# Attention heads in pairs, and the place of the bias masks, in a two-layer hybrid step

### Which function is being tuned?

```python
def blocked_attention(q, k, v, scale):
    ...
        s = jnp.einsum('bqhd,bkhd->bhqk', qblk, k).astype(jnp.float32) * scale
        p = jax.nn.softmax(s, axis=-1).astype(v.dtype)
        return jnp.einsum('bhqk,bkhd->bqhd', p, v)

def neighbourhood_attention(q, k, v, k_ctx, v_ctx, rpb):
    ...
    s_win = jnp.einsum('brjqhd,brjkhd->brjhqk', qb, kg).astype(jnp.float32) * scale + bias[None]
    s_win = jnp.where(jnp.asarray(valid)[None, None, :, None], s_win, NEG_INF)
    s_ctx = jnp.einsum('brjqhd,bchd->brjhqc', qb, k_ctx).astype(jnp.float32) * scale
    p = jax.nn.softmax(jnp.concatenate([s_win, s_ctx], axis=-1), axis=-1).astype(v.dtype)
    ...

def adaln(cvec, w, b):
    m = jax.nn.silu(cvec) @ w + b
    return [t[:, None, :] for t in jnp.split(m, 6, axis=-1)]
```

### What was edited?

Heads go in pairs: 24 pairs instead of 48 heads, two score banks per pair (four in all), one maximum over both heads, two exponentials, one scaling per head, turning into two banks, one copy of both, and the values of the two heads issued block by block into two column groups of one bank. The loop turns pair i-2 and multiplies pair i-3. Chunks are placed every 1.32 pairs in a bank of their own; layer 1's chunks 0 to 3 come last, and their turning into columns follows the last pair. The masks are made between the roots of unit 5 and unit 6. The loads of the first three Hyena weight chunks, into the ring behind the first mixture of experts, now wait for every expert slot that they overlap.

```diff
-        at_head = {int(2.6 * n) + 1: c for n, c in enumerate(chunks[2:])}
+        at_pair = {int(1.32 * n) + 1: c for n, c in enumerate(chunks[2:])}
+        pairs = [(kind, t, hd) for kind in range(2) for t in range(T) for hd in range(0, NH, 2)]
 # TensorE
+                    for r in range(2):
+                        o = open_(pe, "S", 2 * i + r, [("expd", i)], 2 * (i % 2) + r)
...
+                        last = mm(o[:, 0:k1 - k0], q, k)
+                    sig("psum_S").by(last, i)
...
+                    for r in range(2):
+                        o = open_(pe, "PT", 2 * i + r, [("PT", i)], 4 + r)
+                        for b in range(nkeys(pairs[i][1])):
+                            last = pe.transpose(o[:, b * P:(b + 1) * P], PB[i % 2][:, r, b, :], ident)
+                    sig("psum_PT").by(last, i)
...
                     for b in range(n):
+                        for r in range(2):
+                            last = mm(o[64 * r:64 * r + 64, 0:P],
+                                      V[:, 0 if t == 0 else 1 + b, kind * 512 + (hd + r) * 64:kind * 512 + (hd + r) * 64 + 64],
+                                      PTS[i % 2][:, r, b, :], b == 0, b == n - 1)
...
-                for i in range(NU + 2):
+                for i in range(NU + 3):
                     if i < NU:
                         scores(i)
-                    if 1 <= i <= NU:
-                        turn_probs(i - 1)
-                    if i >= 2:
-                        values(i - 2)
-                    if i in at_head:
-                        ada(*at_head[i])
-                    if i - 1 in at_head and at_head[i - 1] in sub0:
-                        turn_row(*at_head[i - 1])
+                    if 2 <= i <= NU + 1:
+                        turn_probs(i - 2)
+                    if i >= 3:
+                        values(i - 3)
+                    if i in at_pair:
+                        ada(*at_pair[i], 7)
+                for n in range(4):
+                    turn_row(1, n)
 # VectorE: maximum of pair i first, then the scaling of pair i-1
+                            link(tt(o[:, :, 0:DEC], o[:, :, 0:DEC], bias[:, t - 1, hd:hd + 2].rearrange("p h r c -> p h (r c)"), ALU.add))
+                        c = negmax[:, 2 * (i % 4):2 * (i % 4) + 2]
+                        link(dve.reduce_max(c, o[:, :, 0:n], AX))
...
+                    if i >= 1:
...
+                        for r in range(2):
+                            pb = PB[j % 2][:, r, 0:n, :]
+                            ins = dve.tensor_scalar(pb, pb, c[:, r:r + 1], None, ALU.mult)
+                        sig("prob").by(ins, j)
 # ScalarE
+                        for r in range(2):
+                            c = 2 * (i % 4) + r
+                            ins = act.activation(PB[i % 2][:, r, 0:n, :].rearrange("p b k -> p (b k)"), ps[:, 2 * (i % 2) + r, 0:n * P], ACT.Exp,
+                                                 bias=negmax[:, c:c + 1], scale=MLA_SCALE if kind == 0 else 1.0, accum_out=rsum[:, c:c + 1])
+                        sig("expd").by(ins, i)
...
+                        o = ps[:, 4:6, 0:n * P].rearrange("p r (b k) -> p r b k", b=n)
+                        sig("PT").by(act.activation(PTS[j % 2][:, :, 0:n, :], o, ACT.Copy), j)
 # GpSimd
-                for n in range(len(units)):
+                def unit_power(n):
                     sig("hms").at(pool, n)
                     power(hrs[:, n % 2, :], hms[:, n % 2, :], 8, "hrs", n)
+                for n in range(6):
+                    unit_power(n)
                 pool.wait_ge(in_bias, 16)
                 for hf in range(2):
...
                     sig("bias").at(pool, hf)
+                for n in range(6, len(units)):
+                    unit_power(n)
 # SyncE
-                for i, k in enumerate(items1[:3]):
-                    sp.wait_ge(down_free[i], NE // 4)
+                for k in items1[:3]:
+                    o = number[k] % 3 * MSLOT
+                    for s in range(o // ESLOT, (o + MSLOT - 1) // ESLOT + 1):
+                        sp.wait_ge(down_free[s], NE // 4)
                     load(k)
```

More of the change, by code:

```diff
@@ L264, in build @@
         cnk = v(RW + 7680, NAW)
-        PB = v(RW + 8192, 2, 3, P)
-        PTS = v(RW + 8960, 2, 3, P)
+        PB = [v(RW + 8192, 2, 3, P), v(RW + 6144, 2, 3, P)]
+        PTS = [v(RW + 8960, 2, 3, P), v(RW + 6912, 2, 3, P)]
         tmp = v(RW + 8192, 2, 512)
@@ L277, in build @@
         junk = v(WORK + D, D)
+        chunks = [(l, n) for l in range(2) for n in range(4, 12)] + [(1, n) for n in range(4)]
+        turn_of = {c: i for i, c in enumerate([(0, n) for n in range(4)] + chunks)}
         items0 = ([("ada", 0, n) for n in range(4)] + [("win", i) for i in range(4)] + [("up",)]
-                  + [("ada", 0, n) for n in range(4, 12)] + [("ada", 1, n) for n in range(12)]
+                  + [("ada", l, n) for l, n in chunks]
                   + [("out", 0), ("out", 1)])
@@ L341, in build @@
                 n += 1
-        chunks = [(0, n) for n in range(4, 12)] + [(1, n) for n in range(12)]
         at_unit = {7: chunks[0], 9: chunks[1]}
-        at_head = {int(2.6 * n) + 1: c for n, c in enumerate(chunks[2:])}
-        sub0 = [(1, n) for n in range(4)]
-        heads = [(kind, t, hd) for kind in range(2) for t in range(T) for hd in range(NH)]
-        NU = len(heads)
+        at_pair = {int(1.32 * n) + 1: c for n, c in enumerate(chunks[2:])}
+        pairs = [(kind, t, hd) for kind in range(2) for t in range(T) for hd in range(0, NH, 2)]
+        NU = len(pairs)
         MLA_SCALE = QK ** -0.5
@@ L440, in ada @@
                 brow = v(RING + (i % 3) * MSLOT + 4096, 512)
-                o = open_(pe, "ada", l * 12 + n, [("ada_row", l * 12 + n)], bank)
+                o = open_(pe, "ada", turn_of[l, n], [("ada_row", turn_of[l, n])], bank)
                 for k in range(KC):
@@ L446, in ada @@
                     last = mm(o[32 * g:32 * g + 32, 0:P], ones[0:1, 0:32], brow[0:1, g * P:(g + 1) * P], False, True)
-                close(last, "ada", l * 12 + n)
+                close(last, "ada", turn_of[l, n])
             def turn_row(l, n):
-                sig("ada_row").at(pe, l * 12 + n)
+                sig("ada_row").at(pe, turn_of[l, n])
                 i = l * 4 + n
                 o = open_(pe, "colT", i, [("colT", i)], i % 2 if l == 0 else None)
-                close(pe.transpose(o[:, 0:P], mrow[:, (l * 12 + n) % 6, :], ident), "colT", i)
+                close(pe.transpose(o[:, 0:P], mrow[:, turn_of[l, n] % 6, :], ident), "colT", i)
             def hT_ready(u, t):
@@ L573, in scores @@
                 def scores(i):
-                    kind, t, hd = heads[i]
+                    kind, t, hd = pairs[i]
                     if i == 0:
@@ L577, in scores @@
                         pe.wait_ge(in_ctxv, 16)
-                    o = open_(pe, "S", i, [("expd", i)])
                     k0, k1 = (0, P) if t == 0 else (P, NTOK + PAST)
[L580 to L585, removed]
+                    for r in range(2):
+                        o = open_(pe, "S", 2 * i + r, [("expd", i)], 2 * (i % 2) + r)
+                        if kind == 0:
+                            q, k = QT[0:QK, hd + r, t * P:(t + 1) * P], KT[0:QK, hd + r, k0:k1]
+                        else:
+                            q, k = (m[64 * r:64 * r + 64, hd // 2] for m in (NQT, NKT))
+                            q, k = q[:, t * P:(t + 1) * P], k[:, k0:k1]
+                        last = mm(o[:, 0:k1 - k0], q, k)
@@ L587, in turn_probs @@
+                    sig("psum_S").by(last, i)
                 def turn_probs(i):
-                    o = open_(pe, "PT", i, [("PT", i)])
                     sig("prob").at(pe, i)
-                    for b in range(nkeys(heads[i][1])):
-                        last = pe.transpose(o[:, b * P:(b + 1) * P], PB[:, i % 2, b, :], ident)
-                    close(last, "PT", i)
+                    for r in range(2):
+                        o = open_(pe, "PT", 2 * i + r, [("PT", i)], 4 + r)
+                        for b in range(nkeys(pairs[i][1])):
+                            last = pe.transpose(o[:, b * P:(b + 1) * P], PB[i % 2][:, r, b, :], ident)
@@ L594, in values @@
+                    sig("psum_PT").by(last, i)
                 def values(i):
[L595 to L598, removed]
+                    kind, t, hd = pairs[i]
+                    o = open_(pe, "O", i, [("OT", i)], 6)
                     sig("PT").at(pe, i)
                     n = nkeys(t)
-                    r = 64 * (hd % 2)
                     for b in range(n):
-                        last = mm(o[r:r + 64, 0:P], V[:, 0 if t == 0 else 1 + b, kind * 512 + hd * 64:kind * 512 + hd * 64 + 64],
-                                  PTS[:, i % 2, b, :], b == 0, b == n - 1)
+                        for r in range(2):
+                            last = mm(o[64 * r:64 * r + 64, 0:P],
```

(65 more changed lines are left out.)

### Where does the old version spend its time?

The page is one execution under the profiler, slowest core; times in us unless marked ns, Lnnn a source line. Parts: engine busy times, 40 slices in busy tenths (PEclk is TensorE's granted clock), DMA queues, the critical chain, the costliest instruction groups (busy, mean ns, idle before and its releaser), DMA issues.

```text
span 1390.0 us, 26450 instructions
## 1 busy us (share of the span) xinstructions
PE 1242.8 (89%) x9235; PEld 715.7 (51%) x9236; DVE 605.2 (44%) x1303; ACT 273.2 (20%) x672; POOL 200.4 (14%) x249
## 2 busy tenths in 40 slices
PE   4899849988978889999989999999996999999996
PEld 3554435655455445555555565343545544555553
DVE  0121453345234334444454433588644233444445
ACT  1111323333010111211223212221011111122111
POOL 1021240000010112222210000111000022221231
PEclk9799968999977999999999999999995998999998
DMA  9542168785252298999993231100028069996794
GB/s 324 189 151 88 61 236 288 247 301 187 83 243 121 91 364 359 407 418 393 400 348 124 73 92 60 61 0 0 1 88 358 0 276 419 382 378 270 295 423 173
DMA packets 80145, 304.79 MB, mean 219 GB/s; under 512 B 10872, under 2 KB 11809, under 8 KB 54729
## 3 DMA queue, kind: packets, MB, share of 16 engines
q1 hardware_dynamic: 77098, 298.66, 55.6%
q10 hardware_dynamic: 2752, 4.53, 0.9%
q0 software_dynamic: 224, 0.61, 0.1%
HBM read 301.52 MB, written 2.24 MB: 219 GB/s over the span
## 4 chain that ended last, share of the span: by engine, by line
PE 83%; DVE 9%; issue 3%; ACT 2%; DMA 1%; SPq 1%; POOL 1%; POOLq 0%; DVEq 0%; ACTq 0%
PE banks L427 80%; DVE arena L950 4%; DMA arena<-in_ada_b 1%; DVE arena L1086 1%; PE banks L591 1%; ACT arena L1541 1%; SPq L1816 1%; POOL arena L1717 1%; PE banks L478 1%; SPq L1814 0%; DVE arena L1096 0%; DVE arena L961 0%; PE banks L791 0%; DVE arena L1084 0%; DVE arena L995 0%
## 5 line engine op out<-in xcount | busy, mean ns | idle before, releaser
L427 PE MATMUL banks<-arena 32*128 32x256 f32 (+12 forms) x8904 | 1196.2, 424 | 83.1 <-issue 17.6
L427 PEld LDWEIGHTS banks<-arena 128*32 128x32 f32 (+5 forms) x8904 | 675.2, 156 | 568.9 <-issue 411.1
L950 DVE TENSOR_TENSOR arena<-banks,arena 128x64 f32<-128x64 f32 (+4 forms) x284 | 113.9, 412 | 109.1 <-PE banks L427 74.6
L950 DVE TENSOR_TENSOR arena<-arena 128x384 f32<-128x384 f32 (+11 forms) x229 | 156.3, 688 | 4.4
L1205 DVE SCALAR_TENSOR_TENSOR arena<-arena 128x768 f32<-128x768 f32 x81 | 83.0, 1024 | 92.7 <-issue 88.5
L1742 POOL COPY arena<-arena 128x256 f32 x79 | 64.1, 812 | 287.5 <-PE banks L427 157.2
L1578 ACT ACTIVATE arena<-banks 128x512 f32<-128x512 f32 x79 | 47.2, 597 | 252.6 <-PE banks L427 252.6
L1215 DVE TENSOR_SCALAR arena<-arena 128x64 f32<-128x64 f32 x79 | 15.4, 195 | 182.0 <-ACT arena L1582 182.0
L1733 POOL TENSOR_TENSOR arena<-arena 128x256 f32<-128x256 f32 x81 | 59.7, 737 | 225.2 <-PE banks L427 225.2
L1716 POOL TENSOR_SCALAR arena<-arena 128x8 f32<-128x8 f32 (+2 forms) x28 | 10.4, 371 | 423.3 <-ACT arena L1438 294.2
L1304 DVE TENSOR_SCALAR arena<-arena 128x385 f32<-128x385 f32 x24 | 11.5, 481 | 82.5 <-ACT arena L1639 82.5
(11 more groups left out here) (144 smaller groups left out, 450.4 us busy)
## 6 DMA issues: line engine op xcount, KB each, us to landing
arena<-in_moe_w_gate SPq DMA_DIRECT2D x64, 1024.0 KB, 8.2
arena<-in_moe_w_up SPq DMA_DIRECT2D x64, 1024.0 KB, 10.2
arena<-in_moe_w_down SPq DMA_DIRECT2D x64, 1024.0 KB, 10.5
arena<-in_ada_w SPq DMA_DIRECT2D x24, 2048.0 KB
arena<-in_hy_w_in SPq DMA_DIRECT2D x6, 2048.0 KB
arena<-in_attn_w_in SPq DMA_DIRECT2D x3, 2048.0 KB
arena<-mod_rows SPq DMA_DIRECT2D x8, 512.0 KB, 9.8
arena<-in_attn_w_out SPq DMA_DIRECT2D x2, 2048.0 KB
```

The lines of the kernel that those rows point to most:

```text
L427: return pe.matmul(out, lhsT, rhs, start=start, stop=stop, skip_group_check=True)
L950: return dve.tensor_tensor(o, p, q, op)
```

### How fast was the old version?

| | us |
|---|---|
| time, median of 3 runs (1391.13 to 1405.95) | 1392.63 |
| profiled execution: its own time / its span | 1391.8 / 1390.0 |
| TensorE busy in the span | 1242.8 (89%) |
| VectorE / ScalarE / GpSimd busy | 605.2 / 273.2 / 200.4 |
| chain that ended last: TensorE / VectorE | 83% / 9% |
| heads: first score matmul to last values matmul, about | 197 to 350 |
| one scores matmul of 384 keys / one exponential of 384 / one maximum of 384 (mean) | 0.53 / 0.58 / 0.56 |
| GpSimd's four mask passes | 186.4 to 200.2 |
| GpSimd idle between the roots of unit 5 and of unit 6 | 120.4 to 144.9 |

### What was expected?

TensorE's throughput was to bound the heads, DMA allowing about the same: 58 + 13 + 33 + 6 = 110 us against 151, plus 5 for waits. Heads end near 308 instead of 348.4, 40 us less: 1353 us, range 1337 to 1375.

### Faster or slower?

Change in run time: -3.3%.

The changed kernel takes 1349.14 us (median of 4 runs, 1345.3 to 1356.73) against 1395.05 us for the kernel before on the same chip: ratio 0.9666, 95% interval 0.9594 to 0.9738, faster. The profiled execution took 1351.24 us with a span of 1349.5 us, 40.5 us less than before. Nearly all of it arises in the heads: the output projection's first matmul, which follows the last head, starts at 308.2 us, before at 350.9.

What follows compares the result with a forecast made beforehand.

Steps and rivals of the forecast that it cites:

- the heads ending near 308 us: End of the attention heads: predicted near 308 instead of 348.4 us, with the layers behind moving up whole.
- pairs halve the hand-overs between engines: Attention heads, almost a chain of TensorE, VectorE and ScalarE: pairing halves the hand-overs; no separate size given.
- a deeper order hides them: Attention heads: pipeline one step deeper, so one pair's exponential (0.58 us per head) runs under another pair's matmuls.
- The pair's time: Long pair on TensorE: scores about 0.9, turning 0.9, values 0.4, chunk 2.6, together 4.8 us; without chunk 2.9 to 3.7.
- The masks: Last projection unit: masks on GpSimd from about 120 us instead of beside it; some 4.5 us go.
- Waits for transfers: Heads: TensorE and DMA limits so near each other that 5 us were added for waits.
- two rates: Heads: TensorE 110 us; DMA about the same, 18 chunks of 2.1 MB at 341 GB/s, 6.1 us each, from 181 us.
- a compute time that was put too high: Heads: long pairs with chunk 58 us, without 13, short pairs 33, filling and draining 6: 110 us against 151 before.
- The way to a slower kernel: Heads: TensorE's gaps keep clock at 0.52, chunk pairs some 9 us, heads about 200, kernel 1440; slower by over 1% 0.03.
- the layers behind move up whole: Layers after the heads: they start earlier by the heads' whole gain, 40 us less.

### Why was the prediction right, and where it was wrong?

The prediction said 1353 us, 40 us off, with the heads ending near 308 us; measured were 1349.14 us and a last head at 307.8 us. The size and the place were right. The way there was not, in four points, and errors that cancel helped the total.

**The main cause.** The heads were predicted to gain because pairs halve the hand-overs between engines and a deeper order hides them. That the matmuls of two heads run at the same time was no reason in it, though it put the values of a pair at 0.4 us, less than half of the 0.87 us that one head's took. The runs show the pairing as the main cause, and less by its hand-overs than by TensorE's own work. With pairs in the old order the output projection started at 310.9 us instead of 350.9, 40.0 of the 42.6 us that the whole change brings there, and the stretch from the last unit to it took 125.3 us instead of 157.0. Of these 31.7 us only 1.9 are idle time of TensorE, which still waited 13.4 us for VectorE's scaling (18.3 before); 29.8 us are its busy time. What pairs bring is this: the matmuls of two heads, which use 64 columns or 64 rows of the array each, run side by side once they stand together. In the changed kernel the values fell from 35.8 to 18.0 us and the neighbourhood scores from 14.5 to 7.3 us, with the same number of matmuls of the same length, while the MLA scores, on 96 rows, stayed at 14.3 and 13.8 us. The Trainium skill, in "TensorEngine Tiling (Array Packing)", section "Key Properties", says that different tiles of the array can load weights and multiply in parallel, and gives up to two times for a dimension of at most 64 in "Theoretical Speedup"; the traces agree, with 1.99 for both groups.

The order alone, on single heads, shortened the same stretch by 24.4 us, to 132.6, so the prediction's reason was a real one too. TensorE's idle time fell from 19.6 to 6.0 us; the other 10.8 us are busy time, at a mean granted clock of 0.97 instead of 0.92. In the middle of these heads TensorE was busy for 15.00 us of 15, so no more could come from waits, and pairs still brought the output projection from 324.9 to 308.1 us (masks behind the last unit in both). On top of the pairs the order added no more than 5 us: it took off the 13.4 us of waiting for the scaling, but 5.8 us of waiting for ScalarE's copy and 4.5 us more for chunks came in their place. So the two together gave 36.3 us of this stretch (42.4 with the masks behind the last unit, as before), less than their sum. Not taken apart are the new places of the chunks, their own bank and the later turning of four rows, which came with the pairs. Before, TensorE was idle for only 1.3 us of the stretch for anything but the scaling, so they had few waits to take off.

**The pair's time was mis-sized.** It was put at 4.8 us for a long pair with a chunk: scores 0.9, turning 0.9, values 0.4, chunk 2.6. Measured were 0.88 us for the values and about 2.2 for the chunk (3.53 of a pair with one against 1.30 without); the scores about 1.5 for MLA heads and 0.8 for neighbourhood heads (2.36 and 1.72 us of scores and values, less 0.88), where 0.9 had been put for both. From one turning to the next, a pair with a chunk came to 4.2 to 5.4 us among the MLA heads and 4.7 among the neighbourhood heads: the values were too low by about as much as the chunk was too high, and the MLA scores too low by 0.6.

**The masks gave nothing at the end.** The prediction took 4.5 us off the path for moving GpSimd's mask passes. VectorE's last unit did become shorter, by 5.4 us (7.5 to 2.1), and the heads began earlier. But with the passes put back behind the last unit, the output projection started at 308.1 us against 308.2, though the heads had begun 6 us later, and the kernel took 1352.03 us at a ratio that can't be told from the change's. The early place made the stretch from the last unit to the output projection 6.1 us longer: 4.8 us of it are busy time of TensorE, at a mean granted clock of 0.89 instead of 0.94, and 1.3 us idle time. The first scores and the first chunk alone took 6.5 us at a granted clock of 0.57 instead of 4.5 us at 1.00, and the wait for the third chunk was 2.2 us longer. With half the bytes per chunk, and so no wait for it, putting the masks back moved the output projection by 4.2 us (one trace each; 0.8 us stood between the two already a unit earlier).

The slowing of VectorE moved along with the masks: at their new place one VectorE step with two SBUF operands took 3.16 us, 0.69 before. From 120 to 140 us TensorE was busy without a gap in both kernels, so no cost of it shows there.

**Waits for transfers were counted at 5 us and cost 14.** With half the bytes per chunk the output projection came 13.7 us sooner, counted from the last unit: 7.4 us less of idle time and 6.3 us less of busy time, at a mean granted clock of 0.96 instead of 0.89. The prediction compared two rates (about 110 us for TensorE, 110 us for 18 chunks at 341 GB/s) and added a little. The transfers reached 388 GB/s, more than was counted on, and still the third chunk came late. SyncE waits 9 us until a small store of modulation rows has landed behind two chunk loads, and only then issues the next loads; TensorE waits 6.6 us for the third chunk, and the granted clock averages 0.60 from 205 to 220 us, where it runs. How much of this is the order of issue and how much the bytes to be moved stays open: the DMA engines were busy for most of SyncE's wait (a share of 1.02 from 183 to 192 us, 0.83 from 192 to 198), half chunks shorten the loads and, to 5.3 us, the wait for the store alike, and no run moves the store alone. Against the wait stood a compute time that was put too high: with half chunks, first score to output projection took 103.5 us, not 110. In the changed kernel this stretch took 117.2 us against 115 predicted (110 and 5), so the two errors nearly cancel, and that is luck.

The way to a slower kernel, a clock that stays down while TensorE waits for pairs, did not come: the granted clock was low only until about 220 us and 1.00 behind it until the heads ended, apart from one window of 15 us at 0.89.

That the layers behind move up whole held: 42.6 us at the start of the output projection, 42.4 us at the first Hyena matmul (735.65 to 693.28 us), 40.5 us in the span.

### What carries over to other kernels?

When heads or other small products use half the columns or rows of TensorE, issue two of them together; count the gain as TensorE's own busy time, apart from what better order saves in waits, and find the split by trying each alone. Time freed ahead of a stage whose first inputs come by DMA may all go into waiting for them, or into a lower clock: look at when those transfers land, and at what holds up their issue, before counting an earlier start. A right total from two rates of the same size is not evidence that either was right.

### What did the runs show of the hardware?

- Twelve values matmuls of two heads took 0.88 us in turn and 1.14 us one head after the other, while the six of a lone head between other work took 0.87 us. So the overlap does not need them interleaved, only together.
- Of the four VectorE steps beside the masks at their old place, the two that read PSUM and SBUF took 420 ns as without them; the two that read two SBUF operands took 2946 and 3848 ns instead of 415 and 957. The Trainium skill, in "SBUF — State Buffer", section "Who interferes with whom", says that a VectorE instruction with two SBUF inputs contends with a GpSimd instruction that reads SBUF, and one with at most one such input, outside the two-port modes, does not; the traces agree, at the masks' new place too, where a step with a PSUM input took 0.69 us as without them and one with two SBUF inputs 3.16 instead of 0.69.
- A store of a few KB took 9.0 us to land when two 2 MB loads had been issued just ahead of it; SyncE issued its next load only then. With loads of half that size ahead of it, SyncE went on 5.3 us after the store was issued.
